# First norm's root beside the modulation with nine chunks on TensorE, and ScalarE taking squares, fixed tiles and value highs of the attention projection

## What was changed

TensorE takes nine of the first 16 modulation chunks instead of eight, and the loads are grouped anew, so that the first group holds the first two chunks of each engine. The norm's sum is taken after TensorE's second chunk; its root is formed on ScalarE ahead of the weight splits, and on VectorE after that engine's second chunk. In the attention projection ScalarE squares the root (R2) in place of VectorE, writes the values' high part in slot 1 and the fixed tiles in slot 11; VectorE writes the values' low part ahead of the heads. The squares and roots now lie in the context half of X, so `mem` is loaded there later; the moves of keys come ahead of the loads of weight tiles T_OUT1 + 2 to T_OUT1 + 4.

```diff
-ADA_PE = 8
+ADA_PE = 9
...
+        def early_group(j):
+
+            return min((j if j < ADA_PE else j - ADA_PE) // 2, 3)
...
-        HSQ = sb("HSQ", [P, 2, NX], offset=arena + 45056)
-        HR = sb("HR", [P, 2, NX], offset=arena + 49152)
-        HT = sb("HT", [P, 2, NX], offset=arena + 53248)
+        R2 = sb("R2", [P, 2, NX], offset=ada_at + 4096)
+        HT = sb("HT", [P, NX], offset=arena + 69632)
+
+        def hsq(j, n):
+            return X[:, 2 * (j % 2):2 * (j % 2) + n // NCTX, 0:NCTX]
+
+        def hr(j, n):
+            return X[:, 4 + 2 * (j % 2):4 + 2 * (j % 2) + n // NCTX, 0:NCTX]
...
-                for j in (i, ADA_PE + i):
-                    load(early(j), adastream[j], f"early_in{j // 4}")
+                for j in (i, ADA_PE + i)[:1 + (ADA_PE + i < ADA_FIRST)]:
+                    load(early(j), adastream[j], f"early_in{early_group(j)}")
...
-            stretch(t, T_OUT1 + RING + 1)
-
-            sp.wait_ge(S("norm_scaled"), of_norm("1a", "scaled", KC))
-            load(X[:, :, 0:NCTX], mem, "mem_in")
+            stretch(t, T_OUT1 + 2)
...
+            stretch(T_OUT1 + 2, T_OUT1 + RING + 1)
             sp.wait_ge(S("k_in"), 16 * 5 * KV_HEADS)
             for n in range(ATT_HEADS):
                 p, c = slice(64 * (n % 2), 64 * (n % 2) + 64), n // 2
@@ -491,6 +501,7 @@
                 move(QB[0:64, n % 3, :], QH[p, c, :], f"q_in{n % 3}")
                 move(QB[64:P, n % 3, :], QH[p, c, :], f"q_in{n % 3}")
                 move(QC[0:64, n % 3, :], QL[p, c, :], f"q_in{n % 3}")
+            load(X[:, :, 0:NCTX], mem, "mem_in")
...
-            norm_sum("0a", "cx")
+                if i == 1:
+                    norm_sum("0a", "cx")
...
-            pe.wait_ge(S("dve_once"), ONCE["att_fixed"])
+            pe.wait_ge(S("act_once"), ACT_ONCE["att_fixed"])
...
+            def norm(n, regions, bias, root=True, between=None):
+
+                if root:
+                    norm_root(n, regions)
                 for k in range(KC):
+                    if k == 3 and between:
+                        between()
...
+            norm_root("0a", "cx")
+            for t in range(2):
                 high(t)
-            norm("0a", "cx", shift((0, 0)))
+            act.wait_ge(S("dve_once"), ONCE["first_gains"])
+            norm("0a", "cx", shift((0, 0)), root=False, between=lambda: high(2))
...
-                rsqrt([(HR[:, j % 2, 0:hi - lo], PS[:, 5 + 2 * (j % 2), 0:hi - lo])], HEAD_DIM, "hn_rsqrt")
-                act.wait_ge(S("hn_rsqrt"), 2 * j + 1)
-                act.activation(HR[:, j % 2, 0:hi - lo], HR[:, j % 2, 0:hi - lo], ACT.Exp,
-                               scale=-0.5).then_inc(S("hn_rsqrt"), 1)
+                r = hr(j, hi - lo)
+                rsqrt([(r, spans(PS[:, 5 + 2 * (j % 2), 0:hi - lo]))], HEAD_DIM, "hn_rsqrt")
+                act.wait_ge(S("hn_rsqrt"), 3 * j + 1)
+                act.activation(r, r, ACT.Exp, scale=-0.5).then_inc(S("hn_rsqrt"), 1)
+                act.wait_ge(S("hn_rsqrt"), 3 * j + 2)
+                act.activation(spans(R2[:, j % 2, 0:hi - lo]), r, ACT.Square).then_inc(S("hn_rsqrt"), 1)
+
+            def values_high():
+                act.wait_ge(S("free_V"), freed_by["V"][T_OUT1 - 10])
+                act.activation(VH[:, :, :, 64:P], const(C_ONE)[:, 0:64].unsqueeze(1).unsqueeze(1).to_broadcast([P, 6, KV_HEADS, 64]),
+                               ACT.Copy)
+                act.activation(VH[:, :, :, 0:64], VA[:, :, :].rearrange("p b (k d) -> p b k d", d=64),
+                               ACT.Copy).then_inc(S("act_once"), 1)
+
+            def fixed():
+                act.wait_ge(S("k_in"), 16 * 5 * KV_HEADS)
+                act.activation(IDR[:, :], const(C_ID), ACT.Copy)
+                act.activation(QC[64:P, :, :], const(C_ID)[64:P, 0:1].unsqueeze(1).to_broadcast([64, 3, NX]), ACT.Copy)
+                for k in range(6):
+                    a = act.activation(H(k)[64:P, :, 0:256], const(C_ID)[64:P, 64:65].unsqueeze(1).to_broadcast([64, 2, 256]), ACT.Copy)
+                a.then_inc(S("act_once"), 1)
...
+                if i == 1:
+                    values_high()
+                if i == SLOTS:
+                    fixed()
...
+            def scaled(n, k, lo, hi):
+                refined(T1[:, k % 2, lo:hi], X[:, k, lo:hi], RS[:, lo:hi], D).then_inc(S("norm_scaled"), 1)
+
+            def norm_root(n, regions):
 
                 lo, hi = span(regions)
                 dve.wait_ge(S("norm_rsqrt"), of_norm(n, "rsqrt", 2))
                 newton([(RS[:, REG[r][0]:REG[r][1]], PS[:, 5 if r == "c" else 6, 0:REG[r][1] - REG[r][0]],
                          T2[:, 0, REG[r][0]:REG[r][1]]) for r in regions], D)
+                for k in range(2):
+                    scaled(n, k, lo, hi)
...
             for i in range(ADA_PE, ADA_FIRST):
                 ada(i)
+                if i == ADA_PE + 1:
+                    norm_root("0a", "cx")
+            modulation(0, ADA_PE, ADA_FIRST)
             modulation(0, 0, ADA_PE)
-            modulation(0, ADA_PE, ADA_FIRST)
             gains(0, 1, PC["n1g"])
-            norm("0a", "cx")
+            dve.sem_inc(S("dve_once"), 1)
+            norm("0a", "cx", root=False)
...
-                dve.wait_ge(S("hn_rsqrt"), 2 * j + 2)
-                newton([(HR[:, j % 2, 0:n], PS[:, 5 + 2 * (j % 2), 0:n], HT[:, 0, 0:n])], HEAD_DIM)
-                refined(dst, dst, HR[:, j % 2, 0:n], HEAD_DIM).then_inc(S("hn_scaled"), 1)
+                dve.wait_ge(S("hn_rsqrt"), 3 * j + 3)
+                r, t2 = hr(j, n), spans(R2[:, j % 2, 0:n])
+                link(dve.scalar_tensor_tensor(t2, spans(PS[:, 5 + 2 * (j % 2), 0:n]), HEAD_DIM * EPS, t2, ALU.add, ALU.mult))
+                link(dve.scalar_tensor_tensor(r, t2, 3.0 * HEAD_DIM, r, ALU.subtract, ALU.mult))
+                refined(spans(dst), spans(dst), r, HEAD_DIM).then_inc(S("hn_scaled"), 1)
...
+            va, vl = (v[:, :, :].rearrange("p b (k d) -> p b k d", d=64) for v in (VA, VL))
+            dve.wait_ge(S("act_once"), ACT_ONCE["v_high"])
+            dve.tensor_tensor(vl, va, VH[:, :, :, 0:64].bitcast(F32), ALU.subtract).then_inc(S("dve_once"), 1)
...
-            va, vl = (v[:, :, :].rearrange("p b (k d) -> p b k d", d=64) for v in (VA, VL))
-            dve.tensor_copy(VH[:, :, :, 64:P],
-                            const(C_ONE)[:, 0:64].unsqueeze(1).unsqueeze(1).to_broadcast([P, 6, KV_HEADS, 64]))
-            link(dve.tensor_copy(VH[:, :, :, 0:64], va))
-            dve.tensor_tensor(vl, va, VH[:, :, :, 0:64].bitcast(F32), ALU.subtract).then_inc(S("dve_once"), 1)
-            dve.tensor_copy(IDR[:, :], const(C_ID))
-            marks = const(C_ID)[64:P, 64:65].unsqueeze(1).to_broadcast([64, 2, 256])
-            for k in range(6):
-                dve.tensor_copy(H(k)[64:P, :, 0:256], marks)
-            dve.wait_ge(S("k_in"), 16 * 5 * KV_HEADS)
-            dve.tensor_copy(QC[64:P, :, :], const(C_ID)[64:P, 0:1].unsqueeze(1).to_broadcast([64, 3, NX])).then_inc(
-                S("dve_once"), 1)
-            dve.wait_ge(S("dve_once"), ONCE["att_fixed"])
+            dve.wait_ge(S("act_once"), ACT_ONCE["att_fixed"])
```

More of the change, by code:

```diff
@@ L70 @@
            ("ffng", 8), ("qs8", 1), ("lamr", 8), ("lami", 8), ("ldt", 8), ("ssd", 2)])
-ONCE = {n: i + 1 for i, n in enumerate(("eps_set", "prm_ready", "c_silu", "v_split", "att_fixed"))}
-ACT_ONCE = {n: i + 1 for i, n in enumerate(("rho_rows", "k_tok", "cols_read", "row_exp", "mask_set", "sel_set"))}
+ONCE = {n: i + 1 for i, n in enumerate(("eps_set", "prm_ready", "c_silu", "first_gains", "v_split"))}
+ACT_ONCE = {n: i + 1 for i, n in enumerate(("rho_rows", "k_tok", "cols_read", "row_exp", "mask_set", "sel_set", "v_high", "att_fixed"))}
 PE_ONCE = {n: i + 1 for i, n in enumerate(("k_turn", "row_cols"))}
@@ L273, in block_program, with spans @@
         VA = sb("VA", [P, 6, 256], offset=arena + 57344)
-        HSQ = sb("HSQ", [P, 2, NX], offset=arena + 45056)
-        HR = sb("HR", [P, 2, NX], offset=arena + 49152)
-        HT = sb("HT", [P, 2, NX], offset=arena + 53248)
+        R2 = sb("R2", [P, 2, NX], offset=ada_at + 4096)
[4 more added lines that the diff above has]
+            return X[:, 4 + 2 * (j % 2):4 + 2 * (j % 2) + n // NCTX, 0:NCTX]
+        def spans(x):
+            return x.rearrange("p (a n) -> p a n", n=NCTX)
         PH01 = sb("PH01", [P, 2, 2, 256], F32R, offset=ada_at)
@@ L614, in ada @@
             def ada(i):
-                pe.wait_ge(S(f"early_in{i // 4}"), 64)
+                pe.wait_ge(S(f"early_in{early_group(i)}"), 64)
                 for k in range(KC):
@@ L880, in head_sum @@
                     pe.wait_ge(S("hn_scaled"), j - 1)
-                pe.matmul(PS[:, 5 + 2 * (j % 2), 0:hi - lo], const(C_BLK), HSQ[:, j % 2, 0:hi - lo],
+                pe.matmul(spans(PS[:, 5 + 2 * (j % 2), 0:hi - lo]), const(C_BLK), hsq(j, hi - lo),
                           start=True, stop=True).then_inc(S("hn_sum"), 1)
@@ L1248, in rsqrt @@
                 a.then_inc(S(sem), 1)
```

(30 more changed lines are left out.)

## What the kernel has to compute

```python
def rms_norm(x, g):
    xf = x.astype(jnp.float32)
    y = xf * lax.rsqrt(jnp.mean(xf * xf, axis=-1, keepdims=True) + EPS)
    return (y * g.astype(jnp.float32)).astype(x.dtype)
...
        mod_x = jnp.split((silu_c @ ada_w[layer] + ada_b[layer])[:, None, :], 6, axis=-1)
        mod_c = jnp.split((silu_cc @ ada_w[layer] + ada_b[layer])[None, None, :], 6, axis=-1)
        hx = rms_norm(x, norm1_g[layer]) * (1 + mod_x[1]) + mod_x[0]
        hc = rms_norm(s_c, norm1_g[layer]) * (1 + mod_c[1]) + mod_c[0]
...
    px = hx @ w_in
    qx = apply_axial_rope(rms_norm(heads(px[..., :nq], ATT_HEADS), q_g), cos, sin)
    kx, vx = kv(px[..., nq:])
    kx = apply_axial_rope(kx, cos, sin)
...
        kc, vc = kv(hc @ w_in[:, nq:])
    k_all = jnp.concatenate([kc, kx], axis=1)
    v_all = jnp.concatenate([vc, vx], axis=1)
```

## Baseline

| what | value |
|---|---|
| time, median of 3 runs (lowest to highest) | 2734.12 us (2724.08 to 2736.72) |
| profiled execution: its time, its span | 2727.04 us, 2725.3 us |
| busy share PE, DVE, ACT, POOL | 90%, 56%, 35%, 41% |
| the chain that ended last: PE, DVE, issue, POOL, ACT | 72%, 13%, 7%, 4%, 3% |
| DMA rate in slices of 1.5 us from 3 to 34.5 us | 369 to 426 GB/s |
| 1067 to 1090 us: busy PE, DVE; granted TensorE clock | 22.87 us, 0.00 us; 0.93 |
| 1090 to 1142 us: busy PE, DVE, ACT; clock | 47.99 us, 49.74 us, 28.99 us; 1.00 |
| 1142 to 1178 us: busy PE, DVE, ACT; clock | 2.97 us, 34.60 us, 7.68 us; 0.55 |

### Its profile

The page is one execution under the profiler, slowest core; times in us unless marked ns, Lnnn a source line. Parts: engine busy times, 40 slices in busy tenths (PEclk is TensorE's granted clock), DMA queues, the critical chain, the costliest instruction groups (busy, mean ns, idle before and its releaser), DMA issues.

```text
span 2725.3 us, 31892 instructions
## 1 busy us (share of the span) xinstructions
PE 2449.7 (90%) x11622; PEld 1979.2 (73%) x11622; DVE 1515.5 (56%) x2033; ACT 953.8 (35%) x1491; POOL 1121.6 (41%) x843
## 2 busy tenths in 40 slices
PE   6999769899999997769989999898798888899999
PEld 5888657788888886546668888676544565688887
DVE  6756756755555543988651222369578534452533
ACT  3312221512121224547652332353343343432322
POOL 1433003344444431347634557345454231344444
PEclk6999879899999998979989999899899899999999
DMA  5323103233333331231123332232300120232323
GB/s 226 116 95 130 47 1 121 88 103 113 109 107 115 103 114 39 82 71 41 45 72 100 100 92 92 77 101 79 114 1 0 44 73 16 84 95 92 100 93 108
DMA packets 68823, 231.69 MB, mean 85 GB/s; under 512 B 8049, under 2 KB 10993, under 8 KB 68593
## 3 DMA queue, kind: packets, MB, share of 16 engines
q1 hardware_dynamic: 68720, 230.35, 26.4%
HBM read 219.57 MB, written 2.10 MB: 81 GB/s over the span
## 4 chain that ended last, share of the span: by engine, by line
PE 72%; DVE 13%; issue 7%; POOL 4%; ACT 3%; DMA 0%; SPq 0%; POOLq 0%; DVEq 0%; ACTq 0%
PE PS L649 51%; PE PS L667 9%; POOL HL L519 4%; PE PS L686 2%; DVE RD L2276 2%; PE PS L618 1%; PE PS L1086 1%; PE PS L910 1%; DVE SM L2260 1%; PE PS L1179 1%; PE PS L1075 1%; DVE STATE L2115 1%; PE PS L792 0%; PE PS L795 0%; DMA EARLY<-adastream 0%
## 5 line engine op out<-in xcount | busy, mean ns | idle before, releaser
L519 POOL TENSOR_TENSOR HL<-RAW,HL 128x512 fp32r<-128x512 f32 x614 | 900.9, 1489 | 1454.7 <-ACT HL L1224 1454.5
L649 PE MATMUL PS<-HA,HL 128*128 128x512 f32 (+1 forms) x2592 | 555.9, 367 | 17.4 <-DVE V L2041 5.1
L649 PE MATMUL PS<-HID,HL 128*128 128x512 f32 (+1 forms) x2832 | 561.8, 360 | 0.0
L649 PE MATMUL PS<-HB,HL 128*128 128x512 f32 (+1 forms) x2592 | 540.0, 360 | 0.0
L649 PEld LDWEIGHTS PS<-HID,HL 128*128 128x128 f32 x2832 | 478.3, 188 | 81.9
L649 PEld LDWEIGHTS PS<-HA,HL 128*128 128x128 f32 x2592 | 445.5, 191 | 108.1 <-issue 31.5
L1224 ACT ACTIVATE HL<-RAW 128x1024 fp32r<-128x1024 f32 x307 | 323.2, 1053 | 498.7 <-PE PS L649 381.2
L649 PEld LDWEIGHTS PS<-HB,HL 128*128 128x128 f32 x2592 | 442.5, 189 | 75.0
L1893 DVE CUSTOM_DVE_ANT_0 ADJ<-ADA,CB 128x1024 f32<-128x1024 f32 x160 | 265.3, 1658 | 8.4 <-DVE X L1815 2.7
L1815 DVE SCALAR_TENSOR_TENSOR X<-PS,MOD,X 128x256 f32<-128x256 f32 (+1 forms) x120 | 75.8, 659 | 330.3 <-PE PS L649 312.2
L667 PE MATMUL PS<-HA,HL 128*128 128x256 f32 (+1 forms) x576 | 137.5, 402 | 61.5 <-DVE HA L1796 49.2
(11 more groups left out here) (372 smaller groups left out, 2744.7 us busy)
## 6 DMA issues: line engine op xcount, KB each, us to landing
RAW<-wstream SPq DMA_DIRECT2D x307, 512.0 KB, 3.5
ADA<-adastream SPq DMA_DIRECT2D x80, 512.0 KB, 3.7
EARLY<-adastream SPq DMA_DIRECT2D x16, 512.0 KB, 14.2
QB<-QH SPq DMA_DIRECT2D x32, 128.0 KB, 2.3
X<-x_in SPq DMA_DIRECT2D x8, 384.0 KB, 6.5
QC<-QL SPq DMA_DIRECT2D x16, 128.0 KB, 2.3
out<-X SPq DMA_DIRECT2D x8, 256.0 KB, 2.2
X<-mem SPq DMA_DIRECT2D x1, 1024.0 KB, 13.3
```

The source lines that it names most:

```text
L519: a = pool.tensor_tensor(HL[:, t % RING, 1, half], RAW[:, t % RAW_RING, half], HL[:, t % RING, 0, half].bitcast(F32), ALU.subtract)
L649: mm = pe.matmul(bank(t % 2, r), w[:, wp, k * P:(k + 1) * P], a[:, ap, lo:hi], start=(k == 0 and (wp, ap) == (0, 0)), stop=(k == nk - 1 an ...
```

## On the chip

Change in run time: -0.42%.

The changed kernel took 2716.71 us (median of 11 runs, 2709.66 to 2721.10), the kernel before 2727.06 us beside it (11 runs, 2720.62 to 2736.72): a ratio of 0.9958, 95% interval 0.9944 to 0.9973. A second timing gave 2717.99 us against 2735.19 us, ratio 0.9937 (0.9919 to 0.9955). The two intervals overlap between 0.9944 and 0.9955. The profiled execution took 2716.71 us, its span is 2714.9 us.

What follows compares the result with a forecast made beforehand. It took TensorE's chunks, then the norm's root and scaling, to bound the first norm, and VectorE the projection's end. 2734.1 - 5.5 - 10 = 2718.6 us, with a little idle clock loss returned 2717 us, range 2705 to 2729 us.

Steps and rivals of the forecast that it cites:

- First norm: Start of the kernel up to the first projection: projection near 57.5 us instead of 62.98 us, 5.5 us gained.
- the term for the chunks: First norm, TensorE: nine chunks at 3.4 us each and the sum take 33.8 us, ending near 52.7 us.
- Gains, scaling and the low part: First norm, between the last chunks and the first projection: these add about 4 us.
- Projection: Attention projection: VectorE sheds 7.5 plus up to 8 us, little of the 8 kept; attention near 1168.5 us, 10 us gained.
- Fixed tiles on ScalarE: End of the attention projection: ScalarE's five microseconds of fixed tiles fit behind its other work.
- Idle clock loss returned: After both gains: a little of the clock loss from idling comes back, 1.6 us, taking 2718.6 to 2717 us.
- The forecast road to a slower kernel: ScalarE becomes the projection's chain, starving VectorE and TensorE; VectorE's chunks outlast TensorE's in first norm: 2750 us; slower by over 0.5%: 0.04.

## Afterwards

### Why the prediction was right, and where its steps missed

The change gains at two places, and it is faster for both. The first projection starts 7.5 to 9.6 us sooner (53.3 to 55.3 us in three profiles, 62.9 us before), because the modulation's chunks start sooner, TensorE takes one more of them, and the norm's root is hidden behind them. Attention's first matmul follows the value copies after 105.2 to 106.6 us instead of 113.6 to 113.8 us, because VectorE no longer writes the tail of values and fixed tiles or forms the roots' squares. Each half alone made the kernel faster: the first norm's alone took 0.9962 of the time before (0.9945 to 0.9979), the projection's alone 0.9955 (0.9938 to 0.9973). The halves add to 21.4 us, more than the whole change gave in either timing; with some 4.6 us of uncertainty on each half, the runs don't settle whether a part of them is lost when they are put together. In one pair of profiles in which the first MLP (the first layer's, from the split of weight tile 40 to that of tile 100) took the same 535 us, the whole change moved the span from 2725.3 to 2708.0 us, 17.3 us.

The forecast was 2717 us from 2734.12 us, a ratio of 0.9937. The two timings gave 0.9958 and 0.9937, the first with an interval of 0.9944 to 0.9973 that ends short of the forecast. That the first median, 2716.71 us, meets the forecast time is luck: the kernel before came out at 2727.06 us beside it, 7.1 us below the time that the forecast started from, and the gain was 10.4 us where 17.1 us were forecast. In the second timing it was 17.2 us, but there too a term that was too small, one that was too large and one that was not seen make up the sum. Step by step:

- **First norm, 5.5 us forecast: under-sized.** The measured gain was 7.5 to 9.6 us. The chunks started 4.08 us sooner in the first profile, as forecast (3.9 us). The step that was mis-sized is the term for the chunks: it priced nine chunks and the norm's sum on TensorE at 33.8 us, with 3.4 us for every chunk, to end at 52.7 us. That price is the one of a stretch at a granted clock of 0.50. In the changed kernel's first profile TensorE ran the first four chunks in 3.87 and 3.84 us a pair, at a granted clock of 0.95 and 0.94, and the whole took 28.1 us, to 46.85 us; in its second profile the granted clock was 0.58 from 18.48 to 24.50 us and 0.50 from 27.2 us on, and the whole took 32.6 us, to 51.09 us. VectorE's last chunk, forecast for about the same time as 52.7 us, ended at 48.97 and 50.94 us: it ended 21.5 us after the root began in both, and the root began at 27.43 and 29.41 us, as it stands behind the first two of TensorE's chunks. So about 2 us of the 9.6 us hang on the clock that an execution happens to get.
- **Gains, scaling and the low part, 4 us forecast: held.** From the end of the last chunk on either engine to the projection 4.2 to 4.4 us passed, where 4 us were forecast. The forecast's own terms, 52.7 and 4 us, add up to 56.7 us and not to its 57.5 us; that is 0.8 us of the miss.
- **Ninth chunk.** The forecast did not price it by itself. With eight chunks on TensorE, VectorE needed 24.2 us from its root to its last chunk, with nine 21.5 us. So the ninth gives 2.6 us, and the start of the loads and the hidden root together give the rest; these two were not run apart.
- **Projection, 10 us forecast: slightly over-sized, with the right mechanism.** The forecast took 7.5 and up to 8 us of work off VectorE, and its busy time from the value copies to attention fell by 15.6 us, from 86.6 to 71.0 us. It said that the key moves, put ahead of a weight tile, would make ScalarE wait for it and give most of the 8 us back. ScalarE did wait, 10.03 us, and VectorE stood idle for 8.66 us. With that one tile loaded ahead of the moves, attention started 96.4 us after the value copies instead of 105.4 us, and the kernel took 0.9907 of the time before. The step that missed is which head is late: only the last root was held to be late, 5.5 us behind the tile's landing and with some 11 us of work behind it. The split stands ahead of the last two heads' roots, and 16.66 us passed from the first late root's refinement (1152.54 us) to attention (1169.20 us); the last root's refinement began 9.9 us behind the landing (1158.14 us), with 11.1 us to attention. Counted from the first value copy, which came 1.05 us sooner than in the trace that the forecast was read from, the moves were released after 67.6 us (forecast 68.1 us) and the tile landed after 84.4 us (forecast 87.1 us), as the 20 moves took 12.8 us to issue where 15.2 us were put. That took back 2.7 us of the miss: 8.2 us were gained where 10 us were forecast.
- **Fixed tiles on ScalarE, forecast to fit: held.** They ran from 1154.84 to 1159.71 us, and VectorE's low parts, until 1169.15 us, ended after them.
- **Idle clock loss returned, 1.6 us: not seen.** From 1141 us to attention's start the granted clock was 0.58, where the same wait before had 0.55. From attention's first matmul to the split of weight tile 212 the changed kernel took 769.7 to 771.0 us in three profiles, the kernel before 768.5 to 769.1 us, so nothing came back there either.
- **A term that was missing.** The first MLP took 534.5 to 536.6 us or 541.3 to 543.3 us, by whether half a weight tile, 24 matmuls, takes 4.16 or 4.24 us. In the first pair of profiles the changed kernel had the long one and the kernel before the short one, so 7.4 us of the gain were not to be seen: 9.6 + 8.2 - 7.4 = 10.4 us, the difference of the spans 2725.3 and 2714.9 us (the other stretches differ by up to 1.6 us and cancel). Three profiles of each kernel show both pitches in both, so the change is not needed for the long one; whether it makes it more or less frequent was not measured, nor what share it has in the timed medians. The median of the kernel before alone moved from 2727.06 us in the first timing to 2734.73 and 2735.19 us in later ones, a step of the same size, but which pitch those runs had was not measured.

The forecast road to a slower kernel, ScalarE becoming the chain, came true in its first part: ScalarE waited, VectorE starved for 8.66 us and TensorE for 10.18 us. But the 15.6 us of work taken off VectorE there outweighed the wait, and the first norm became shorter although half of the time of VectorE's chunks behind the root ran beside GpSimd.

In the first norm a VectorE chunk operation took 1.23 us alone and 2.05 to 2.17 us when it started while GpSimd wrote the low parts (38.91 us, beside GpSimd's row from 37.65 to 46.62 us in the changed kernel). The Trainium skill's page "SBUF — State Buffer", in "Who interferes with whom", says that a VectorE instruction with two SBUF inputs contends with a GpSimd instruction that reads SBUF, through a shared read interface. The trace agrees: the chunk reads two tiles, GpSimd's operation reads the tile and its high part, and the four operations that start between 38.91 and 45.65 us are 0.82 to 0.94 us longer than the others. The one that started at 37.64 us, 0.01 us ahead of GpSimd's row, was not.

### What to carry to other kernels

When fixed work leaves the engine that ends last, look next at what the new engine's program order puts behind a load: here one 512 KB tile, queued behind 20 small moves, was worth 9.0 us, as much as the half of the change around it. A forecast of such a wait has to count everything that stands behind it in that order, not only the last item. Before a difference of a few us is put down to an edit, compare stretches that the edit does not touch, in more than one profile of either kernel.

### What the runs showed of the hardware beyond what was expected

TensorE runs one and the same loop at two steady pitches, 4.16 and 4.24 us for 24 matmuls (half a weight tile), with TensorE busy throughout and a granted clock of 1.00 in both: from 540 to 600 us it was 348 matmul records in one execution of the changed kernel and 341 in another. One profile of the changed kernel holds both, 8.32 us a tile up to its last quarter and 8.48 us there; what picks one was not found.

On TensorE two modulation chunks, of two moving columns each, are 32 matmul records in 3.87 us at a granted clock of 0.95, and five are 80 records in 17.23 us at 0.50, that is 0.121 against 0.215 us each. The stretch of the kernel before that looked like a fixed 3.4 us a chunk had a granted clock of 0.50 from 22.87 to 50.30 us and was thus one at the lower of the two levels, 1.2 GHz. The Trainium skill's page "TensorE: Matmul & The Clock Gate", in Part 1, lists two states in its table, 1.2 and 2.4 GHz. The trace agrees, by the 0.50 of this stretch and the 1.00 of the MLP.

The stretch between the splits of weight tiles 212 and 218, also untouched, took 201.3 to 203.4 us in six profiles and 207.9 to 211.5 us in four, again in both kernels. Its cause stays open.
